# The up and gate weights of an expert in four loads instead of two

### What does this kernel compute?

```python
def hier_moe(h, lw):
    t = h.reshape(-1, D_MODEL)                    # 640 x 1024
    ...                                           # group, top 2 of its 8 experts, their shares
    a = jnp.einsum('td,edf->tef', t, lw['w_up'])    # w_up:   32 x 1024 x 256
    g = jnp.einsum('td,edf->tef', t, lw['w_gate'])  # w_gate: 32 x 1024 x 256
    act = jax.nn.silu(g) * a * combine[:, :, None]
    out = jnp.einsum('tef,efd->td', act, lw['w_down'])  # w_down: 32 x 256 x 1024
```

### What does the change do?

`load_ug` issues four loads of 0.5 MB for an expert instead of two of 1 MB. Each partition holds eight consecutive feature rows of the weights; the first two loads bring the first four of them (up, gate), the last two the other four. In DRAM a partition's piece is 4 KB instead of 8 KB. The first two loads count on the semaphore of before, the last two on another, for which semaphores of the start of the kernel are used again; `UG_HALF` is what those already hold. TensorE waits for the first semaphore ahead of slice 0 and for the second ahead of slice 4.

```diff
+    ug_half_in = ada_a_in
...
+    UG_HALF = [16 * sum(q % 6 == r for q in range(N_ADA2)) for r in range(RING)]
...
         def load_ug(ex, r):
-            for n, w in enumerate((io["w_up"], io["w_gate"])):
-                sp.dma_start(w_ug[r][:, n].rearrange("p h k c -> p (h k c)"),
-                             w[0][bass.ds(ex, 1)].rearrange("a (p i) c -> p (a i c)", p=P)).then_inc(ug_in[r], 16)
+            for h, s_in in enumerate((ug_in, ug_half_in)):
+                for n, w in enumerate((io["w_up"], io["w_gate"])):
+                    sp.dma_start(w_ug[r][:, n, h].rearrange("p k c -> p (k c)"),
+                                 w[0][bass.ds(ex, 1)].rearrange("a (p h k) c -> p h (a k c)", p=P, h=2)[:, h]
+                                 ).then_inc(s_in[r], 16)
...
             for n in range(8):
                 h, k = n // 4, n % 4
+                if n == 4:
+                    pe.wait_ge(ug_half_in[r], landed(j0, d, 32) + UG_HALF[r])
```

### What did one profiled run look like?

One profiled execution on the slowest core, in us unless ns is written; L12 is line 12 of the kernel. 1 busy time (PEld: TensorE's weight loads), 2 busy tenths in 40 slices (PEclk: granted clock), 3 DMA queues, 4 the chain that ended last, 5 costly groups with the idle time before them and its releaser, 6 DMA issues.

```text
span 884.4 us, 15734 instructions
## 1 busy us (share of the span) xinstructions
PE 833.2 (94%) x6168; PEld 663.4 (75%) x6168; DVE 537.0 (61%) x1124; ACT 323.2 (37%) x654; POOL 213.5 (24%) x187
## 2 busy tenths in 40 slices
PE   5999999999999999999999999994999999999786
PEld 4787687888889999999999998872555555555431
DVE  3568255868599888897951494287534333345345
ACT  5256654555653435334522232342111111111213
POOL 0000000011244546354200040202133333324230
PEclk9999999999999999999999999995999999999899
DMA  8973643790022333323450257779899999999978
GB/s 331 354 283 143 201 160 117 206 313 23 24 74 70 97 96 96 88 57 95 129 204 26 96 146 248 209 298 352 359 415 418 414 417 415 417 414 413 412 279 330
DMA packets 91809, 204.28 MB, mean 231 GB/s; under 512 B 11842, under 2 KB 59954, under 8 KB 79192
## 3 DMA queue, kind: packets, MB, share of 16 engines
q1 hardware_dynamic: 82696, 181.72, 56.9%
q0 software_dynamic: 9040, 21.57, 6.6%
HBM read 189.30 MB, written 23.15 MB: 240 GB/s over the span
## 4 chain that ended last, share of the span: by engine, by line
PE 79%; DMA 6%; DVE 6%; ACT 4%; issue 2%; POOL 1%; SPq 1%; POOLq 0%; ACTq 0%; DVEq 0%
PE pair L950 12%; PE pair L1604 11%; PE pair L1606 11%; PE pair L1605 11%; PE pair L978 6%; PE pair L1796 4%; DMA w_ug<-in_w_gate 3%; PE pair L1615 3%; PE pair L1613 3%; PE pair L1611 3%; PE pair L935 2%; PE pair L1813 2%; PE pair L1823 2%; DMA ya<-expert_rows 1%; DMA xg<-h_rows,lists 1%
## 5 line engine op out<-in xcount | busy, mean ns | idle before, releaser
L1604 PE MATMUL pair<-hT,hi 128*128 128x320 f32 x384 | 125.4, 327 | 1.5 <-ACT p_s L2245 1.5
L1605 PE MATMUL pair<-hT,hi 128*128 128x320 f32 x384 | 118.7, 309 | 0.0
L1606 PE MATMUL pair<-hT,lo 128*128 128x320 f32 x384 | 118.7, 309 | 0.0
L950 PE MATMUL pair<-w_ug,xgT 128*64 128x256 f32 x928 | 109.5, 390 | 2.5 <-DMA w_ug<-in_w_gate 1.3
L2503 DVE TENSOR_TENSOR lo<-raw,hi 128x512 fp32r<-128x512 f32 x112 | 98.1, 898 | 14.6 <-ACT hi L2179 14.3
L2179 ACT CAST hi<-raw 128x512 fp32r<-128x512 f32 x112 | 67.9, 622 | 76.7 <-POOL raw L1553 38.3
L950 PEld LDWEIGHTS pair<-w_ug,xgT 128*64 128x64 f32 x928 | 66.3, 140 | 36.4 <-issue 6.9
L1120 ACT ACTIVATE sa<-pair 64x256 f32<-64x256 f32 (+1 forms) x37 | 13.2, 357 | 190.2 <-PE pair L950 149.2
L1604 PEld LDWEIGHTS pair<-hT,hi 128*128 128x128 f32 x384 | 72.2, 188 | 4.3 <-issue 1.9
L1605 PEld LDWEIGHTS pair<-hT,hi 128*128 128x128 f32 x384 | 72.2, 188 | 1.8
L978 PE MATMUL pair<-w_dn,actT 128*64 128x512 f32 x296 | 71.8, 606 | 1.2 <-issue 0.8
(11 more groups left out here) (416 smaller groups left out, 1744.0 us busy)
## 6 DMA issues: line engine op xcount, KB each, us to landing
w_ug<-in_w_up SPq DMA_DIRECT2D x32, 1024.0 KB
w_ug<-in_w_gate SPq DMA_DIRECT2D x32, 1024.0 KB
w_dn<-in_w_down SPq DMA_DIRECT2D x32, 1024.0 KB
ada_a<-in_w_ada SPq DMA_DIRECT2D x14, 1024.0 KB, 12.4
raw<-in_w_ada SPq DMA_DIRECT2D x10, 1024.0 KB, 6.2
raw<-in_w_in SPq DMA_DIRECT2D x16, 512.0 KB, 4.1
raw<-in_w_in SPq DMA_DIRECT2D x32, 256.0 KB, 4.7
expert_rows<-cond POOLq DMA_DIRECT2D x1, 5120.0 KB, 19.5
```

The costliest lines, as they stand in the source:

```text
L950: x = pe.matmul(bank[2 + d % 2][g * SL:(g + 1) * SL, 0:DE], rows, w_ug[r][:, g, h, k, :], start=(n == 0), stop=(n == 7))
L1604: pe.matmul(out, st[0], mv[0], start=first, stop=False, skip_group_check=adds)
L1605: pe.matmul(out, st[0], mv[1], start=False, stop=False, skip_group_check=adds)
L1606: return pe.matmul(out, st[1], mv[0], start=False, stop=last, skip_group_check=adds)
```

### What were the times without the change?

| | before |
|---|---|
| median of 3 runs | 886.23 us (886.12 to 886.63) |
| profiled execution: time / span | 886.24 us / 884.4 us |
| TensorE busy | 833.2 us (94%) |
| VectorE busy | 537.0 us (61%) |
| ScalarE busy | 323.2 us (37%) |
| GpSimd busy | 213.5 us (24%) |
| DMA, mean over the span | 231 GB/s, 204.28 MB |
| mean granted clock | 0.979 |

### Faster or slower?

The edit cost 0.55% of the run time.

The kernel became slower. Measured beside each other, the changed kernel took 890.16 us (median of 6 runs, 889.59 to 892.97) against 886.17 us (median of 6, 885.51 to 886.63). The ratio is 1.0055, with a 95% interval of 1.0045 to 1.0065: 4.0 to 5.8 us more.

What follows compares the result with a forecast made beforehand. The prediction took the DMA engines to bound the kernel from about 620 us to the end of the expert weights. An earlier TensorE start gave 886.2 - 1.5 = 884.7 us, range 882.8 to 886.8.

Steps and rivals of the forecast that it cites:

- the last weights land when they did: End of the expert weights: no byte moves and 4 KB pieces ran at 414 GB/s, so arrival was expected unchanged.
- this way to slower: Weight stream mixed with gathers and scatters: 4 KB pieces cost 1%, 1.5 us more, 887.5 us; slower by over 0.2% 0.16.
- The gain, 1.5 us from starting on the first half: Late tiles: TensorE begins on half the weights, a tile ends about 1.76 us earlier, 1.5 us reaching the end.
- Gathers: Near the end: smaller weight packets may let gathers through sooner (5.72 us for the last), up to another 1 us.
- Bound: From about 620 us to the end of the expert weights the DMA engines bound the kernel, at 415 GB/s.

### Why was the prediction wrong?

**Main cause.** The change made the weight loads slower, and the loads set the end. An expert's up and gate weights came in pieces of 4 KB per partition instead of 8 KB, and this alone, with two loads of 1 MB as before, took the kernel to 889.77 us, 3.3 us (2.0 to 4.4) over the kernel before it, with the stream at 410 GB/s instead of 415. Twice as many loads, with pieces of 8 KB kept, cost another 1.6 us (0.8 to 2.5) at 415 GB/s. The two add up to 4.9 us, which is what the change measured. The four loads of the change without its early start cost 5.5 us (4.1 to 6.9), so there may be a part that only both together cost.

**The step that failed: "the last weights land when they did".** The prediction took pieces of 4 KB as free, because a later load with such pieces (the expert rows, 863 to 870 us) ran at 414 GB/s, as fast as the weights with 415. The last tile but two had its weights at 842.60 us instead of 837.55. In the 150 us from 650 on the weight stream ran at 409 GB/s, and this 1.4% is 2.5 us at the end of the stream. The two rates that the prediction compared were of different traffic. The 415 GB/s held gathers and scatters, which took 13% of the engines' time at an estimated 41.9 us of it per MB; the expert rows ran alone. Per megabyte the engines spent 38.8 us on weights in pieces of 8 KB and 39.7 us on the expert rows (both worked out from bytes and busy shares), so the price of 4 KB was there to be read before the change. With the up and gate weights in pieces of 4 KB it was 39.6 us. The expert rows also had been written shortly before; whether that matters was not tried. The prediction did name this way to slower, as 1% of two thirds of 230 us, 1.5 us, with 887.5 us; it measured 1.4% of the stream, and the loss before 650 us came on top.

The Trainium skill, DMA: Bandwidth & Descriptors, "iDMA fabric", gives 408.7 GB/s for a lone stream of 1 MiB loads with 4 KiB rows. This case's 409 to 410 GB/s is close to it, in a stream of which two thirds came in such pieces and which had gathers and scatters beside it.

**What the prediction left out: the loads before the expert products.** It looked at the stream only once it was saturated. But by 650 us the DMA had moved 1.0 MB less than before. The first six expert loads share the time up to 625 us with row stores and the first gather, which was awaited until 616.9 us, and the first tile began 2.0 us later. What had been issued until then was in by 625 us in both kernels, and the queue was nearly empty until the first reload of a slot, which waits for the first tile's end and was issued 1.2 us later, worth 0.5 MB at 415 GB/s. And the reload started slowly: from 625 to 630 us the DMA moved 209 instead of 399 GB/s. With the first six loads whole again, and all others split, the kernel took 888.68 us: about 2.4 of the 4.9 us came back. Since the DMA never idles afterwards, what isn't loaded early is late at the end. Why the reload starts slowly isn't known. 4 KB pieces alone account for 0.3 MB less by 650 us, four loads alone for 0.24 MB, and both together for 1.0 MB.

**The gain, 1.5 us from starting on the first half.** The mechanism was right: with only the last four experts split, the transposes ahead of the last gather began at 847.2 instead of 849.0 us in the profiled execution. The size at the end was too high: over all executions this kernel's time was 0.3 us under the kernel before (from 1.2 less to 0.4 more, so that a gain isn't shown). In the full change the gain was 0.6 us by the difference to the same loads awaited together (891.38 us), within the noise of the two. There TensorE waited 1.56 us ahead of one late tile and 1.92 us inside it, and its clock was granted at 0.50 from 844 to 848 us, so the down products took 3.32 us instead of 1.94. The tile after it then started with no wait for weights at all, and there was nothing for an early start to cut. That the split wait causes the low clock isn't shown: the kernel before has such a stretch too (3.64 us for products of 2.02, at 829 us).

**Gathers.** That smaller weight packets would let them through sooner didn't come true: the last one took 5.63 us instead of 5.72, and the first was awaited until 616.9 us, where before no tile waited for it.

**Bound.** That the DMA bounds this part held. It is why a loss of 1.4% in its rate outweighed everything that TensorE's earlier start could give.

### What carries over to other kernels?

Where a saturated stream of loads sets the end, the consumer's start is worth at most the last wait, but each per cent of the stream is paid over its whole length: before cutting loads finer, cost the new shape of the pieces over the whole stream. Two rates under different traffic don't compare; the engines' time per megabyte, from each queue's bytes and busy share, does. If an early start is wanted, cut only the last loads, where the wait is, and keep whole the first ones and those that refill an empty queue. That kept the loss away here (885.20 beside 885.54 us); a gain isn't shown.

### What was not expected of the hardware?

- Loads that fill partitions 0 to 63 and 64 to 127 in turn moved 250 GB/s at a DMA share of 1.03, where the same bytes by even and odd partitions moved 415 GB/s at 1.02: 1057.8 against 887.03 us. The even and odd cut agrees with the port table of the Trainium skill, SBUF — State Buffer, "Door 1: The DMA port swizzle"; that the ports are the cause was not measured otherwise.
- The DMA busy share didn't tell 250 from 415 GB/s, nor 409 from 415. The rate does.
- A packet more in the queue cost a DMA engine about 10 ns. This is an estimate from 38.8 and 39.6 us of engine time per MB at 137 and 219 packets per MB, with pieces of 8 KB and with two thirds of the bytes in pieces of 4 KB.
- SyncE's issue of one load grew with the pieces. The median issue of a gate load was 0.38 us before, 1.12 us after the change, 0.60 us with four loads by even and odd partitions, and 2.38 us with two loads in 4 KB pieces. In the last of these SyncE had no more loads to issue than before, so the time probably went with the pieces that were waiting.
- From 650 to 850 us SyncE waited 92 us for TensorE to free a slot before the change and 7 us after it: it had been far ahead and became nearly always busy. The last gate load was issued at 839.7 instead of 823.0 us. The DMA share stayed at 1.02 to 1.03, so the engines stayed fed.
